# Two extra 512-column products per slot in the first eight tiles of a sparse-attention stage

## The edit

At the end of a slot, if its head belongs to one of the first eight tiles and both this slot and the one before had a transposition, TensorE multiplies the identity by the first 512 columns of the keys, twice, into the TP bank that the next transposition overwrites. Nothing reads these results, no semaphore is added, and no other engine's instructions change.

```diff
+            def keep_busy(at):
+
+                m = first_chunk[at[0]] + at[1]
+                for _ in range(2):
+                    pe.matmul(TP[(m + 1) % 2][:, :, :], ident[:, :], bkT[:, 0:512], start=True, stop=True)
+
...
                     count_undone(n // HEADS + 1)
                 if turned_at(s - 1):
                     values(*turned_at(s - 1))
+                    if turned_at(s) and tile_of(n) < 8:
+                        keep_busy(turned_at(s))
             values(*turned_at(len(in_order) - 1))
```

## What the kernel has to compute

```python
def _dsa_attend(q, qi, wi, pos_q, k, v, ki, topk):
    dots = jnp.einsum('nthd,nsd->ntsh', qi, ki) * IDX_DIM ** -0.5
    score = jnp.einsum('ntsh,nth->nts', jax.nn.relu(dots), wi) * IDX_HEADS ** -0.5
    score = jnp.where(admissible[None], score, -jnp.inf)
    _, sel = lax.top_k(score, topk)
    ...
    s = jnp.einsum('ntkgd,ntjkd->ntkgj', qg, kg) * HEAD_DIM ** -0.5
    s = jnp.where(sel_ok[:, :, None, None, :], s, -jnp.inf)
    p = jax.nn.softmax(s, axis=-1)
    return jnp.einsum('ntkgj,ntjkd->ntkgd', p, vg).reshape(N, T, B_Q)
```

## Baseline

| | before |
|---|---|
| time, median of 3 runs | 5988.29 us |
| lowest and highest run | 5953.06 and 5989.53 us |
| the profiled execution | 5996.06 us, span 5994.1 us |
| PE busy | 5631.1 us, 94% of the span |
| PEld busy | 3521.3 us, 59% |
| DVE busy | 3295.9 us, 55% |
| ACT busy | 2939.6 us, 49% |
| granted TensorE clock, mean over the span | 0.965 of full speed |

### One profiled run, no edit

One profiled execution on the slowest core, in us unless ns is written; L12 is line 12 of the kernel. 1 busy time (PEld: TensorE's weight loads), 2 busy tenths in 40 slices (PEclk: granted clock), 3 DMA queues, 4 the chain that ended last, 5 costly groups with the idle time before them and its releaser, 6 DMA issues. The chain is left out here.

```text
span 5994.1 us, 78080 instructions
## 1 busy us (share of the span) xinstructions
PE 5631.1 (94%) x25717; PEld 3521.3 (59%) x25717; DVE 3295.9 (55%) x9525; ACT 2939.6 (49%) x5968; POOL 110.3 (2%) x190
## 2 busy tenths in 40 slices
PE   9999999999899977899999999999999999896998
PEld 4555555555799954565566666666666667443443
DVE  2111111111576758887888887777777764354554
ACT  1222222222566654566766767776777765121332
POOL 0000000000111100000000000000000000000000
PEclk9999999999999988999999999999999999698999
DMA  4111111111511131111000000000000000314443
GB/s 146 49 60 47 49 60 47 49 60 46 158 54 44 38 111 28 46 31 34 10 13 11 10 7 13 7 7 7 7 7 7 3 5 2 111 55 152 151 156 118
DMA packets 221321, 301.83 MB, mean 50 GB/s; under 512 B 38178, under 2 KB 176994, under 8 KB 220834
## 3 DMA queue, kind: packets, MB, share of 16 engines
q1 hardware_dynamic: 208594, 256.79, 13.5%
q0 software_dynamic: 12368, 40.71, 1.8%
HBM read 189.92 MB, written 120.08 MB: 52 GB/s over the span
## 5 line engine op out<-in xcount | busy, mean ns | idle before, releaser
L429 PE MATMUL t_zp<-t_w,t_xT 128*128 128x456 f32 (+1 forms) x3696 | 1410.5, 541 | 6.1 <-DVE t_w L363 5.3
L1092 PE MATMUL p_IX<-p_ikT,p_iq 128*128 128x512 f32 (+3 forms) x2272 | 1078.2, 581 | 87.8 <-ACT p_relu L1168 87.3
L1119 PEld LDWEIGHTS p_OP<-p_bv,p_PT 128*128 128x128 f32 x6336 | 851.9, 195 | 397.0 <-issue 334.9
L429 PEld LDWEIGHTS t_zp<-t_w,t_xT 128*128 128x128 f32 x3696 | 695.3, 190 | 661.2 <-issue 654.0
L1083 PE MATMUL p_SC<-p_bkT,p_bq 128*128 128x512 f32 (+3 forms) x1728 | 848.1, 573 | 53.0 <-DVE p_mc L1248 49.9
L1119 PE MATMUL p_OP<-p_bv,p_PT 128*128 128x65 f32 x6336 | 819.6, 271 | 22.0 <-ACT p_o L1203 13.8
L1168 ACT ACTIVATE p_relu<-p_IX 128x512 f32<-128x512 f32 (+3 forms) x1136 | 625.5, 566 | 358.7 <-PE p_IX L1092 336.1
L1092 PEld LDWEIGHTS p_IX<-p_ikT,p_iq 128*128 128x128 f32 x2272 | 430.8, 196 | 604.6 <-issue 405.3
L1283 DVE SCALAR_TENSOR_TENSOR p_X<-p_relu,p_iw,p_X 128x1024 f32<-128x1024 f32 (+7 forms) x546 | 608.5, 1115 | 237.8 <-ACT p_relu L1168 231.2
L231 ACT ACTIVATE t_z<-t_zp,t_rstd 128x456 f32<-128x456 f32 (+1 forms) x231 | 146.9, 636 | 1130.6 <-PE t_zp L429 1130.6
L1248 DVE CUSTOM_DVE_ANT_0 p_S<-p_SC,p_bias 128x512 f32<-128x512 f32 (+3 forms) x864 | 552.5, 642 | 254.8 <-PE p_SC L1083 207.7
(11 more groups left out here) (254 smaller groups left out, 5136.8 us busy)
## 6 DMA issues: line engine op xcount, KB each, us to landing
scr_qkT<-t_qT SPq DMA_DIRECT2D x33, 960.0 KB, 3.7
scr_part<-w_o POOLq DMA_DIRECT2D x96, 198.0 KB, 2.2
f_part<-scr_part SPq DMA_DIRECT2D x32, 594.0 KB, 4.8
t_x<-in_x_prompt SPq DMA_DIRECT2D x32, 512.0 KB, 3.7
f_gate<-scr_gate SPq DMA_DIRECT2D x32, 512.0 KB, 7.2
f_x<-in_x_prompt SPq DMA_DIRECT2D x32, 512.0 KB, 3.4
out_y_p<-f_y POOLq DMA_DIRECT2D x32, 512.0 KB, 6.4
p_iq<-scr_qkT SPq DMA_DIRECT2D x120, 128.0 KB, 2.9
```

What stands on the lines that cost most here:

```text
L429: mm = pe.matmul(bank(u, p, c)[:, 0:n], xT[:, p, k, :], w[:, k, a:a + n], start=(k == 0), stop=(k == KD - 1))
L1092: pe.matmul(index_bank(index_ring[t, k])[:, 0:w], iq[:, t % 2, h, :], ikT[:, 512 * c:512 * c + w], start=True, stop=True).then_inc(i_ready, 1)
L1119: mm = pe.matmul(OP[n % 2][:, 0:HD + 1], PT[:, m % 2, b, :], bv[:, 4 * g + b, s * (HD + 1):(s + 1) * (HD + 1)], start=(g == 0 and b == 0), ...
```

## Timing with the edit

The kernel now needs 0.73% more time.

The kernel became slower: 6001.21 us against 5958.47 us (medians of 20 runs each, taken side by side), a ratio of 1.0073 with a 95% interval from 1.0056 to 1.009. On 5958 us that is +43 us, between 33 and 54. The runs of either kernel fall into two groups some 34 us apart (before 5950 to 5961 and 5988 to 5993 us, after 5984 to 6008 and 6022 to 6038 us), the profiled execution of each lies in the upper group, and inside either group the kernels differ by about 40 us.

What follows compares the result with a forecast made beforehand. The prediction took no engine as saturated in the first eight sparse-stage tiles, TensorE and VectorE taking turns. Filler 113 us, minus 46 idle, minus 33 from the clock, gave +34 us and a forecast of 6020 us, range 5972 to 6066.

Steps and rivals of the forecast that it cites:

- filler 113 us: First eight sparse-stage tiles: 130 products in 65 slots at 0.87 us each, at full clock, add 113 us of TensorE.
- 46 us of idle time used: First eight sparse-stage tiles: of TensorE's 66 us idle, 20 excluded, the filler runs free in 46 us at best.
- 33 us given back by the clock: First eight sparse-stage tiles: if filler lifts the clock to full speed, the real products shrink by some 33 us.
- the wait at the start: Start of the first eight sparse-stage tiles: 20 of TensorE's 66 us idle, taken as not usable by the filler.
- In tiles 0 to 3 it may come out even or gain a few us: Sparse stage, tiles 0 to 3, filler in 21 slots: no loss, or a gain of a few us.
- no cost to tile 8: Sparse stage behind the filler: the prediction said that after tile 8 nothing changes.
- nearly all of its 34 us into tiles 4 to 7: Tiles 4 to 7: slots last about 4 us with little TensorE idle time, so nearly all of +34 us falls there.
- the filler would be nearly hidden: First eight tiles: the clock and VectorE's waits give more, kernel about 5975 us; no separate chance given.
- the filler costs 83 us: First eight tiles: only 15 us absorbed, 15 given back, 6071 us; slower by over 1% had chance 0.20.

## Review

### Why the prediction was right

The forecast was 6020 us, 32 us above a time before of 5988 us, a slowdown of 0.5%; measured was a slowdown of 0.73% (0.56 to 0.9), 43 us on the 5958 us that more runs gave for the time before. The direction, the place and the mechanism (filler against idle time and clock) held, and the cost was forecast somewhat low. Two of the three terms, though, came out right in part by luck, as shown below.

**The main cause.** In tiles 4 to 7 of the sparse stage the filler takes more of TensorE than there was idle time and than the raised clock gives back, so TensorE became the limit: it idles 4 of 224.6 us there, against 32 of 193.4 us before, and these four tiles take 31.2 us longer. With the filler in these tiles alone they took 224.4 us and the kernel was 0.5% slower; with the filler in tiles 0 to 3 alone the kernel's time did not measurably change (ratio 1.0004, 0.9981 to 1.0028). That it is occupancy and not a fixed price per product shows in the count: one, two and three products per slot made the four tiles 8.6, 31.2 and 65.7 us longer. The first product is mostly free, the third costs 34.5 of the 39 us that it occupies. That every product costs the same share, the other reading, would have made the steps equal.

**The sum, term by term.** It was: filler 113 us, minus 46 us of idle time used, minus 33 us given back by the clock, so +34 us. The trace after gives, for tiles 0 to 7:

- Filler: 65 slots x 1.78 us from start to start at full clock = 116 us. The forecast of 113 us was right.
- Idle time used: TensorE idled 33.8 us in tiles 0 to 3 and 31.9 us in tiles 4 to 7 before, 18.0 and 4.0 us after: 44 us. The size of 46 us was right, its reason was not (below).
- Given back by the clock: the kernel's own products held TensorE for 85.6 and 161.5 us before; after, the busy time less the filler is 107.3 - 21 x 1.78 = 69.9 and 220.6 - 44 x 1.78 = 142.2 us: 35 us less. The 33 us were near, but this is a remainder, and not all of it is the clock (below).
- Together +37 us, measured from the first scores to the end of tile 7. As the third term is a remainder, this agreement is no test of it.

The 46 us came from 66 us of TensorE's idle time less 20 us "as the wait at the start". But that wait is one of VectorE, and nearly all of it lies ahead of these tiles; TensorE meanwhile waited for a DMA and, from 2187.43 us on, was at work without a gap (start, duration, line, operation, and in brackets the idle time before it):

```profile
2201.39 0.29 DVE L1248 CUSTOM_DVE_ANT_0 p_S<-p_SC,p_bias 128x128 f32<-128x128 f32 x1 [19.62 <-PE p_SC L1083]
2187.43 13.59 PE L1128 MATMUL p_OP<-p_ikT 128*128 128x512 f32 x24 [22.15 <-DMA p_bv<-out_dsa_v]
```

The 22 us that TensorE still idles after the change are other time, above all waits for ScalarE in tiles 0 to 3:

```profile
PE p_IX L1092 <- ACT p_relu L1176: 12.5, 4, 4.1
PE p_OP L1119 <- ACT p_o L1211: 5.0, 3, 3.0
```

That 20 us and 22 us are of like size is luck.

The 33 us supposed that the clock reaches full speed in all eight tiles; it rose from 0.77 to 0.92 in tiles 0 to 3 and from 0.92 to 0.99 in tiles 4 to 7. The forecast took the busy time times what the clock lacks: 33 us before (0.23 x 85.6 + 0.08 x 161.5). In the same way 7 us are left after (0.08 x 69.9 + 0.01 x 142.2), which makes an estimate of 26 us from the clock. How the other 9 us divide stays open; the windows show that about 13 fewer of the kernel's own matmul instructions fall into them after (299 and 708 without the filler, against 305 and 715), and that tile 8 holds nine more.

**What was slightly off.** "In tiles 0 to 3 it may come out even or gain a few us": they lost 6.0 us. 5.1 of these arose in tiles 0 and 1 (39.75 us from the first scores to the end of tile 1 before, 44.84 after), where VectorE, after the first scores, waited for scores three more times, 2.9 us in all; tiles 2 and 3 came out within 0.9 us. The forecast also gave no cost to tile 8, which has no filler but took 2.7 us longer (60.31 against 57.63); tile 9 took 61.52 us in both. The forecast put nearly all of its 34 us into tiles 4 to 7, which took 31.2 us more; the 6.0 and 2.7 us beside them make about 40 in the traces.

**The rivals.** The reading that the filler would be nearly hidden (5975 us) fell, because VectorE had little to gain: its busy time in tiles 4 to 7 stayed at 165 to 166 us, and it had waited only 1.9 us for scores there before. The reading that the filler costs 83 us, because only 15 us of idle time are used and 15 given back, fell with the 44 us used and the 26 to 35 given back; but it takes only one product more per slot to come near that size, a ratio of 1.0134.

### What to carry to other kernels

A filler that keeps TensorE's clock up is free at most up to the idle time of TensorE plus what the clock returns, and both are to be read stage by stage before it goes in: here 32 us of idle time and some 19 us of return (a remainder) in tiles 4 to 7, against 78 us of filler. Below that bound it isn't free either: one product per slot, 39 us, still made these tiles 8.6 us longer and left TensorE idle for 14.4 us, nearly all of it in waits for VectorE to empty a score bank (8.8 us) and for ScalarE's relus (5.1 us). A raised clock is not a gain in time by itself: with one product per slot the clock rose to 0.97 and nothing was gained (ratio 1.0009, 0.9987 to 1.003), and VectorE had waited only 1.9 us for scores in these tiles before. The sum of the three terms, made from one page and a few windows, came to 34 us where 43 were measured; two of its terms came near the right size for reasons that did not hold, so one such hit does not show that the sum can be trusted in another kernel.

### What the runs showed of the hardware

With one filler product per slot the granted clock in tiles 4 to 7 rose from 0.92 to 0.97, with two to 0.99, with three to 1.00: 0.05 of the 0.08 came with the first product. The filler of one stretch did little for the clock of the next: with the filler in tiles 0 to 3 alone their clock was 0.92 as with the full change, but tiles 4 to 7 after them ran at 0.94, near the 0.92 without any filler. Tile 8, behind the filler, ran at 1.00 with the full change and at 0.94, as in the kernel before, with the filler in tiles 4 to 7 alone; it took 60.31 us in both. There too the higher clock alone saved nothing.
